# Attention's meta values: one whole-width float32 matmul becomes four half-width float32r matmuls on split values

## The chip, the cores and the metric

The kernel runs on one core of a Trainium2 chip. The metric is the device time of one execution in microseconds (us); the value compared is the median of the runs shown. Engines are named as the profile names them: PE (TensorE, with PEld for its weight loads), DVE (VectorE), ACT (ScalarE), POOL (GpSimd) and SP (SyncE, which here issues all DMAs).

## What is computed

One layer of a mixer for 2064 prompt rows (16 meta tokens and 2048 tokens) and eight decode rows. The part that the change touches is the sliding-window attention of the prompt, for one block of 128 queries:

```python
keys = concat([meta(k), band(kb)])            # 16 meta keys, then 256 keys of two blocks
vals = concat([meta(v), band(vb)])
s = einsum('bnqhgd,bnchd->bnhgqc', q, keys) * HEAD_DIM ** -0.5
prob = softmax(concat([where(mask, s, NEG_BIG), sink_col]))[..., :-1]
o = einsum('bnhgqc,bnchd->bnqhgd', prob, vals)          # 8 heads of 64, 2 key/value heads
att = o * silu(gate)
y = x + concat([att, hgrn]) @ w_out
```

## The kernel before

The program is three stages written one after the other: a recurrent stage (`h_` names), the attention stage (`a_`), and the output projection (`o_`). Each stage writes its engines' programs as generators, and the stages are interleaved by hand at their `yield` points, so the tail of one overlaps the head of the next. The order of instructions on each engine is what the code says; semaphores alone tie the engines together.

The prompt is cut into 17 tiles of 128 rows, tile 0 holding the meta and decode rows. Attention runs over tiles 1 to 16: tiles 2 to 9 in a hardware loop of two tiles a turn, the others written out. Large products are done as three float32r matmuls of high and low halves (`project`, L1827 to L1829; scores, L1856 and L1857). The probabilities times values (`values`, L1881, L1882 and L1885) are plain float32 matmuls.

In one tile, for four pairs of heads j:

- `scores` on PE writes 272 scores a head (16 meta, 256 band); `maxima` on DVE (L1637) masks them and takes the maximum; `exps` on ACT makes `PRB` (band, L1443) and the 16 columns of `PM` (meta, L1445), each with a running sum.
- `turn_p` on PE transposes `PRB` into the PSUM tile `pt` (L1864, L1865), and after the last pair also `PM` (L1867), all eight heads in one 128x128 transpose; `place_p` on ACT copies `pt` to `PTS` (L1455) and, after the last pair, to `PMT` (L1454).
- `values` on PE multiplies `PTS` by `V` into `bank_o`, and after the last pair `PMT` by `VMD` (L1885), a block-diagonal 128x512 matrix: rows of one head's 16 meta values in that head's 64 columns. `VMD` is zeroed by POOL and filled by eight small DMAs (L1276) from `V_meta` once, at the start of the stage.
- `o_norm` on DVE (L1659) divides by the denominators (`denominators`, L1648 to L1653) into `o_nat`; `mix` on POOL multiplies by the gate into `MIX`; SP stores `MIX` to `mixed`.

The last pair of a tile is finished inside the next tile's iteration: PE projects half of the next tile's keys and values (12 matmuls of 256 columns), then does `values(last, 3)` with L1885, then `turn_q` (L1844). On DVE the same place is `denominators(last)`, `gate_plus`, `o_norm(last)`, `place_v`, then the maxima of the first pair. On ACT it is `place_p(last, 3)`, `place_q` and `gate`. In tiles 10 to 14 ACT and DVE also split the weights of the output stage (L2194, L2230) just ahead of that place.

Of the kernel before, what the change touches and what calls it, by code (L numbers as in the profile page):

```python
# [20 lines left out]
F32 = mybir.dt.float32  # L21
# [6 lines left out]
P = 128  # L28
# [1061 lines left out]
def attention_stage(nc, common, before, x_prompt, x_sample, meta_tokens, w_in, norm_w, q_norm_w, k_norm_w, sinks, sinks_rows,  # L1090
# [4 lines left out]
    with ExitStack() as ctx:  # L1095
# [3 lines left out]
        def sem(name):  # L1099
            return nc.alloc_semaphore(name="a_" + name)  # L1100
# [21 lines left out]
        neg_sink = sb("neg_sink", [P, AH])  # L1122
        kss, kvar, krstd = sb("kss", [P, KVH]), sb("kvar", [P, KVH]), sb("krstd", [P, KVH])
        qss, qvar, qrstd = sb("qss", [P, AH]), sb("qvar", [P, AH]), sb("qrstd", [P, AH])
        k_nat = sb("k_nat", [P, KVH * HD])
        v_nat = sb("v_nat", [P, KVH * HD])
# [4 lines left out]
        sq_q = squares("sq_q", [P, HW])  # L1131
        sq_k = squares("sq_k", [P, KVH * HD])
        QS = sb("qs", [P, AH, 2, HD], F32R)
# [3 lines left out]
        V_meta = sb("v_meta", [META, KVH * HD])  # L1137
        VMD = sb("vmd", [P, HW])
        G = [sb(f"g{i}", [P, HW]) for i in range(2)]
# [10 lines left out]
        PRB = [sb(f"prb{i}", [P, 2, 2 * P]) for i in range(2)]  # L1150
        PM = sb("pm", [P, AH, META])
        PTS = sb("pts", [P, 2, 2 * P])
        PMT = sb("pmt", [P, P])
        o_nat = sb("o_nat", [P, HW])
        MIX = sb("mix", [P, HW])


# [16 lines left out]
        sums_added, v_meta_spread = sem("sums_added"), sem("v_meta_spread")  # L1174
        max_begun = sem("max_begun")
        sink_negated, buffers_zeroed = sem("sink_negated"), sem("buffers_zeroed")
        h_loaded = [sem(f"h_loaded{i}") for i in range(2)]
# [15 lines left out]
        s_scored, s_step, s_exped, sp_turned, sp_placed = sem("s_scored"), sem("s_step"), sem("s_exped"), sem("sp_turned"), sem("sp_placed")  # L1193
        s_pv, s_scratch, s_back = sem("s_pv"), sem("s_scratch"), sem("s_back")

# [6 lines left out]
        def heads(ap):  # L1202
            return ap.rearrange("p (h d) -> p h d", d=HD)
# [21 lines left out]
        def sync(sp):  # L1225
# [45 lines left out]
            yield  # L1271
            sp.wait_ge(v_placed, 1)
# [9 lines left out]
            sp.wait_ge(o_normed, 1)  # L1282
            sp.dma_start(sample_o, s_o[:, :]).then_inc(s_scratch, 16)
            sp.wait_ge(s_scratch, 16)
            for kv in range(KVH):
                src = sample_o.rearrange("(b x g) (y d) -> x y b g d", b=NS, x=KVH, y=KVH)[kv, kv]
                dst = s_nat[s_rows, kv * HW // 2:(kv + 1) * HW // 2].rearrange("b (g d) -> b g d", d=HD)
                sp.dma_start(dst, src).then_inc(s_back, 16)
            load_h(tile(0, 3))
# [18 lines left out]
            sp.dma_start(new_win_k, k_nat[:, :]).then_inc(rest_stored, 16)  # L1308
            sp.dma_start(new_win_v, v_nat[:, :]).then_inc(rest_stored, 16)
# [6 lines left out]
        def gpsimd(pool):  # L1316
# [29 lines left out]
            def mix(t):  # L1346

                pool.wait_ge(o_normed, t.n + 1)
                pool.wait_ge(g_ready, t.n + 1)
                wait(pool, mix_stored, 16 * t.n)  # L1350
                pool.tensor_tensor(MIX[:, :], o_nat[:, :], G[t.slot][:, :], ALU.mult).then_inc(mix_done, 1)

# [9 lines left out]
            yield  # L1362
            pool.memset(VMD[:, :], 0.0)
            pool.memset(QZ[:, :], 0.0)
# [27 lines left out]
        def scalar(act):  # L1392
# [37 lines left out]
            def place_q(t, a):  # L1430
                act.wait_ge(q_turned, 2 * (t.n - 1) + a + 1)
                wait(act, scored, 4 * (t.n - 1))
                act.activation(QT[:, 4 * a:4 * a + 4, :].rearrange("p h t -> p (h t)"), bank_t[:, :], ACT.Copy).then_inc(q_placed, 1)
# [134 lines left out]
        def vector(dve):  # L1568
# [72 lines left out]
            def sink_add(t):  # L1641
                dve.wait_ge(m_ready, 4 * t.n)
                dve.tensor_tensor(sink_in[:, :], sink[:, :], neg_m[:, :], ALU.add).then_inc(sink_added, 1)

            def denominators(t):
                dve.wait_ge(sink_exped, t.n)
                dve.wait_ge(exped, 4 * t.n)
                dve.tensor_tensor(den[:, :], row_sum[:, :], sink_e[:, :], ALU.add).then_inc(sums_added, 1)  # L1648
                dve.wait_ge(sums_added, t.n)
                dve.tensor_tensor(den[:, :], den[:, :], row_sum_meta[:, :], ALU.add).then_inc(den_done, 1)  # L1650
                dve.wait_ge(den_done, t.n)
                wait(dve, o_normed, t.n)
                dve.reciprocal(rden[:, :], den[:, :]).then_inc(rden_done, 1)  # L1653

            def o_norm(t):
                dve.wait_ge(o_ready, t.n)
                dve.wait_ge(rden_done, t.n)
                wait(dve, mix_done, t.n)
                dve.tensor_tensor(heads(o_nat[:, :]), heads(bank_o[:, :]), rden[:, :].unsqueeze(2).to_broadcast([P, AH, HD]),  # L1659
                                  ALU.mult).then_inc(o_normed, 1)  # L1660

            def place_v(t):

                dve.wait_ge(v_copied, t.n + 1)
                wait(dve, pv_done, 4 * (t.n - 1))
                if first_tile(t):
                    dve.tensor_copy(V_meta[:, :], v_nat_0[0:META, :])
                dve.tensor_copy(V[t.slot][:, :], vals(t)).then_inc(v_placed, 1)
# [69 lines left out]
            def iteration(t0, t1, t2, last, mask, tail=True, ahead=True, more=True):  # L1738
                if tail:
                    denominators(last)  # L1740
                gate_plus(t0)
                if tail:
# [23 lines left out]

            dve.wait_ge(s_back, 32)
            dve.wait_ge(g_ready, 1)
# [7 lines left out]
            last, t0, end = tile(0, TILES - 3), tile(0, TILES - 2), tile(0, TILES - 1)  # L1776
            denominators(last)
            gate_plus(t0)
            o_norm(last)
# [17 lines left out]
            gate_mul(t0)  # L1797
            denominators(t0)
            gate_plus(end)
            o_norm(t0)  # L1800
# [13 lines left out]
            yield  # L1814
            denominators(end)
            o_norm(end)
            yield

        def tensor(pe):
# [40 lines left out]
            def turn_p(t, j):  # L1860
# [101 lines left out]
            project(t2, kv_bank(t2), 2, range(0, 4))  # L1962
            pe.wait_ge(v_meta_spread, AH * 16)
            values(t1, 0)
# [621 lines left out]
```

## Time and profile before

| what | value |
|---|---|
| median of 3 runs (lowest, highest) | 1209.45 us (1209.21, 1210.47) |
| time of the profiled execution | 1214.57 us |
| its span | 1212.7 us |
| PE busy | 1170.2 us (96%) |
| DVE, ACT, POOL busy | 627.7, 396.3, 266.5 us |
| chain that ended last, share of PE | 87% |

The span is what the profiler saw between the first and the last instruction; the time of that execution is a little longer. A row of the timeline gives the start, the length and the line of an instruction, or of several merged ones. Matmuls are pipelined: the length of a matmul overlaps the next one, so what one of them costs is read from start to start, not from its length.

### The profile page before, as it was taken

The page shows a single profiled execution, that of the slowest core. Times are in us where ns is not written, and L with a number is a line of the kernel's source. Part 1 is how long each engine was busy: PE and PEld are TensorE (multiplying, and loading weights), DVE is VectorE, ACT ScalarE, POOL GpSimd, SP SyncE. Part 2 cuts the span into 40 slices and gives each one's busy share as a digit, 9 for nine tenths or more (in the row PEclk, how much of TensorE's full clock was granted, in tenths as well). Part 3 has the DMA queues.
Part 4 walks back from the last instruction along what each step waited for, and adds up shares of the span by engine and source line. Part 5 has one row for each costly group of instructions (what it writes and reads, how often), then busy time and mean ns, then how long its engine had stood idle before and what let it go on. Part 6 is the DMA issues. An engine that isn't in the chain of part 4 may idle for free.

```text
span 1212.7 us, 25603 instructions
## 1 busy us (share of the span) xinstructions
PE 1170.2 (96%) x9462; PEld 970.8 (80%) x9462; DVE 627.7 (52%) x1687; ACT 396.3 (33%) x1178; POOL 266.5 (22%) x273
## 2 busy tenths in 40 slices
PE   6999999999999999999698999999999998999999
PEld 5787888788888878877577888888888887888887
DVE  6656555555555555558625554555566663222221
ACT  6411222222222222224114555555565652000110
POOL 0003332233233323224302232223223220000000
PEclk9989999999999999999888999999999999999999
DMA  8532111111111111127114312111111122334341
GB/s 271 174 105 88 47 48 57 61 61 61 61 61 61 61 61 61 45 87 258 45 52 142 122 43 78 52 43 62 68 45 45 44 105 71 125 130 148 112 139 37
DMA packets 47273, 104.07 MB, mean 86 GB/s; under 512 B 5024, under 2 KB 17824, under 8 KB 47200
## 3 DMA queue, kind: packets, MB, share of 16 engines
q1 hardware_dynamic: 47216, 103.31, 24.2%
q8 instruction: 35, 0.57, 0.2%
q14 instruction: 22, 0.18, 0.0%
HBM read 66.04 MB, written 38.26 MB: 86 GB/s over the span
## 4 chain that ended last, share of the span: by engine, by line
PE 87%; DVE 4%; ACT 3%; issue 3%; DMA 2%; POOL 0%; SPq 0%; DVEq 0%; POOLq 0%; ACTq 0%
PE h_bank_a L873 5%; PE h_bank_b L873 5%; PE o_bank L2283 5%; PE o_bank L2285 5%; PE o_bank L2284 5%; PE h_bank_b L875 5%; PE h_bank_b L874 5%; PE h_bank_a L875 5%; PE h_bank_a L874 5%; PE h_bank_t L857 3%; PE a_bank_a L1827 3%; PE a_bank_a L1828 3%; PE a_bank_a L1829 3%; PE a_bank_b L1827 3%; PE a_bank_b L1828 2%
## 5 line engine op out<-in xcount | busy, mean ns | idle before, releaser
L336 POOL TENSOR_TENSOR h_lv<-h_lv,h_tt 128x256 f32<-128x256 f32 x96 | 85.6, 891 | 270.1 <-PE h_near_b L899 91.8
L591 DVE TENSOR_TENSOR h_lv<-h_lv,h_tt 128x256 f32<-128x256 f32 x96 | 41.1, 428 | 140.1 <-PE h_near_a L899 67.7
L2283 PE MATMUL o_bank<-o_w_hi,o_m_hi 128*128 128x512 f32 x272 | 109.8, 404 | 0.0
L2285 PE MATMUL o_bank<-o_w_hi,o_m_lo 128*128 128x512 f32 x272 | 106.8, 393 | 0.0
L873 PE MATMUL h_bank_b<-h_w_hi,h_h_hi 128*128 128x512 f32 x256 | 106.4, 416 | 0.1
L2284 PE MATMUL o_bank<-o_w_lo,o_m_hi 128*128 128x512 f32 x272 | 106.4, 391 | 0.0
L873 PE MATMUL h_bank_a<-h_w_hi,h_h_hi 128*128 128x512 f32 x256 | 104.5, 408 | 0.0
L875 PE MATMUL h_bank_b<-h_w_hi,h_h_lo 128*128 128x512 f32 x256 | 100.7, 393 | 0.0
L874 PE MATMUL h_bank_b<-h_w_lo,h_h_hi 128*128 128x512 f32 x256 | 100.3, 392 | 0.0
L875 PE MATMUL h_bank_a<-h_w_hi,h_h_lo 128*128 128x512 f32 x256 | 100.2, 391 | 0.0
L874 PE MATMUL h_bank_a<-h_w_lo,h_h_hi 128*128 128x512 f32 x256 | 99.9, 390 | 0.0
L1637 DVE CUSTOM_DVE_ANT_0 a_sm<-a_sc,a_hidden,a_neg_sink 128x272 f32<-128x272 f32 x128 | 59.1, 499 | 77.1 <-PE a_sc L1857 77.1
L2238 DVE TENSOR_TENSOR o_y<-o_bank,o_x 128x512 f32<-128x512 f32 (+1 forms) x34 | 23.4, 690 | 130.2 <-PE o_bank L2285 130.2
L1443 ACT ACTIVATE a_prb<-a_sm,a_neg_m 128x256 f32<-128x256 f32 x128 | 64.4, 503 | 71.1 <-DVE a_neg_m L1637 71.0
L1827 PE MATMUL a_bank_a<-a_w_hi,a_h_hi 128*128 128x512 f32 (+1 forms) x208 | 78.4, 377 | 0.0
L1828 PE MATMUL a_bank_a<-a_w_lo,a_h_hi 128*128 128x512 f32 (+1 forms) x208 | 75.1, 361 | 0.0
L1829 PE MATMUL a_bank_a<-a_w_hi,a_h_lo 128*128 128x512 f32 (+1 forms) x208 | 74.8, 359 | 0.0
L1827 PE MATMUL a_bank_b<-a_w_hi,a_h_hi 128*128 128x512 f32 (+1 forms) x200 | 74.2, 371 | 0.1
L2187 ACT ACTIVATE o_m_hi<-o_bank 128x512 fp32r<-128x512 f32 x34 | 20.3, 598 | 165.0 <-PE o_bank L2273 165.0
L1828 PE MATMUL a_bank_b<-a_w_lo,a_h_hi 128*128 128x512 f32 (+1 forms) x200 | 71.8, 359 | 0.0
L1829 PE MATMUL a_bank_b<-a_w_hi,a_h_lo 128*128 128x512 f32 (+1 forms) x200 | 71.7, 359 | 0.0
L1623 DVE RECIPROCAL a_g_exp<-a_g_exp 128x128 f32<-128x128 f32 x68 | 62.0, 936 | 0.0
(274 smaller groups left out, 2727.8 us busy)
## 6 DMA issues: line engine op xcount, KB each, us to landing
h_split<-h_h_hi SPq DMA_DIRECT2D x17, 512.0 KB, 3.3
h_split<-h_h_lo SPq DMA_DIRECT2D x17, 512.0 KB, 4.1
a_h_hi<-h_split SPq DMA_DIRECT2D x17, 512.0 KB, 3.5
a_h_lo<-h_split SPq DMA_DIRECT2D x17, 512.0 KB, 4.4
h_x<-x_prompt SPq DMA_DIRECT2D x16, 512.0 KB, 3.4
o_m<-mixed SPq DMA_DIRECT2D x16, 512.0 KB, 4.9
o_x<-x_prompt SPq DMA_DIRECT2D x16, 512.0 KB, 4.3
y_prompt<-o_y SPq DMA_DIRECT2D x16, 512.0 KB, 3.0
```

The lines of the kernel that those rows point to most:

```text
L336: ins = pool.tensor_tensor(new[:, :, 0, :], old[:, :, 0, :], right.unsqueeze(2).to_broadcast([P, HW // (2 * b), b]), ALU.mult)
L873: pe.matmul(out[:, :], h_hi[t.slot][:, k, :], hi, start=(k == 0), stop=False)
L874: pe.matmul(out[:, :], h_hi[t.slot][:, k, :], lo, start=False, stop=False)
L875: ins = pe.matmul(out[:, :], h_lo[t.slot][:, k, :], hi, start=False, stop=(k == KT - 1))
L1443: act.activation(PRB[j % 2][:, i, :], SM[j % 2][:, i, META:KEYS], ACT.Exp, bias=neg_m[:, h:h + 1], scale=-1.0, accum_out=row_sum[:, h:h + 1])
L1623: dve.reciprocal(g_exp[:, c], g_exp[:, c]).then_inc(g_recip, 1)
L1827: pe.matmul(out[:, 0:w], h_hi[t.slot][:, k, :], hi, start=(k == 0), stop=False)
L1828: pe.matmul(out[:, 0:w], h_hi[t.slot][:, k, :], lo, start=False, stop=False)
L1829: ins = pe.matmul(out[:, 0:w], h_lo[t.slot][:, k, :], hi, start=False, stop=(k == KT - 1))
L2283: pe.matmul(out, hi, w_hi[a][:, k, :], start=(k == 0), stop=False)
L2284: pe.matmul(out, hi, w_lo[a][:, k, :], start=False, stop=False)
L2285: ins = pe.matmul(out, lo, w_hi[a][:, k, :], start=False, stop=(k == KT - 1))
```

## The change

The meta product is done in float32r on halves. The meta values are split once into a high half `v_meta_hi` and a rest `v_meta_lo` (they lie in `QT` until that is first used). The probabilities of the meta keys are laid out in `PM` twice for each key/value head: rows 0 to 63 of the transposed `PMT` hold the high half of four heads' probabilities, rows 64 to 127 the rest. `VMH` holds the high values under both, `VML` (64 rows) the low values under the first. So for each key/value head one matmul over 128 rows gives high times high and rest times high, and one over 64 rows gives high times low; each writes 256 columns.

For this `exps` writes every meta probability twice, so its sum is twice as large and `denominators` takes half of it; `turn_p` transposes two blocks in place of one; `place_p` copies `PTS` first and then two blocks of `PMT`, rounding them; a new step on DVE, `meta_low`, subtracts the rounded half from `pt` in rows 64 to 127; `values` waits for it (`pm_split`). The values are spread by 24 DMAs in place of 8. Apart from this `o_norm` writes into `MIX` and `mix` multiplies there in place, `o_nat` is gone, and some small tiles and `k_nat` share memory with `QS`, for which `new_win_k` is stored earlier and the last `q_split` waits for that store.

```diff
             def exps(t, j):
-                    ins = act.activation(PM[:, h, :], SM[j % 2][:, i, 0:META], ACT.Exp, bias=neg_m[:, h:h + 1], scale=-1.0,
+                    meta = SM[j % 2][:, i, 0:META].unsqueeze(1).to_broadcast([P, 2, META])
+                    ins = act.activation(PM[:, h // 4, :, h % 4, :], meta, ACT.Exp, bias=neg_m[:, h:h + 1], scale=-1.0,
                                          accum_out=row_sum_meta[:, h:h + 1])
...
             def place_p(t, j):
+                act.activation(PTS[:, :, :], pt[:, :, 0:2 * P], ACT.Copy).then_inc(p_placed, 1)
                 if j == 3:
-                    act.activation(PMT[:, :], pt[:, 0, 2 * P:3 * P], ACT.Copy)
-                act.activation(PTS[:, :, :], pt[:, :, 0:2 * P], ACT.Copy).then_inc(p_placed, 1)
+                    act.activation(PMT[:, :, :], pt[:, :, 2 * P:3 * P], ACT.Copy).then_inc(pm_split, 1)
...
+            def meta_low(t):
+
+                dve.wait_ge(pm_split, 2 * t.n - 1)
+                dve.tensor_tensor(PMT[64:P, :, :], pt[64:P, :, 2 * P:3 * P], PMT[64:P, :, :].bitcast(F32), ALU.subtract).then_inc(pm_split, 1)
+
...
             def turn_p(t, j):
                 if j == 3:
-                    ins = pe.transpose(pt[:, 0, 2 * P:3 * P], PM[:, :, :].rearrange("p h k -> p (h k)"), ident[:, :])
+                    for kv in range(KVH):
+                        ins = pe.transpose(pt[:, kv, 2 * P:3 * P], PM[:, kv, :, :, :].rearrange("p c g k -> p (c g k)"), ident[:, :])
...
             def values(t, j):
                 if j == 3:
-                    pe.matmul(bank_o[:, :], PMT[:, :], VMD[:, :], start=False, stop=True).then_inc(o_ready, 1)
+                    pe.wait_ge(pm_split, 2 * t.n)
+                    for kv in range(KVH):
+                        out = bank_o[:, kv * HW // 2:(kv + 1) * HW // 2]
+                        pe.matmul(out, PMT[:, kv, :], VMH[:, kv, :], start=False, stop=False)
+                        ins = pe.matmul(out, PMT[0:64, kv, :], VML[:, kv, :], start=False, stop=(kv == 1))
+                    ins.then_inc(o_ready, 1)
...
             for h in range(AH):
-                kv = h // (AH // KVH)
-                sp.dma_start(VMD[h * META:(h + 1) * META, h * HD:(h + 1) * HD], V_meta[:, kv * HD:(kv + 1) * HD]).then_inc(v_meta_spread, 16)
+                kv, g = h // (AH // KVH), h % (AH // KVH)
+                for copy in range(2):
+                    at = (copy * 4 + g) * META
+                    c, source = slice(g * HD, (g + 1) * HD), slice(kv * HD, (kv + 1) * HD)
+                    sp.dma_start(VMH[at:at + META, kv, c].bitcast(F32), v_meta_hi[:, source].bitcast(F32)).then_inc(v_meta_spread, 16)
+                    if copy == 0:
+                        sp.dma_start(VML[at:at + META, kv, c].bitcast(F32), v_meta_lo[:, source].bitcast(F32)).then_inc(v_meta_spread, 16)
...
+            sp.wait_ge(k_normed, TILES)
+            sp.dma_start(new_win_k, k_nat[:, :]).then_inc(rest_stored, 16)
             store_mixed(tile(0, TILES - 2))
...
-                pool.tensor_tensor(MIX[:, :], o_nat[:, :], G[t.slot][:, :], ALU.mult).then_inc(mix_done, 1)
+                pool.tensor_tensor(MIX[:, :], MIX[:, :], G[t.slot][:, :], ALU.mult).then_inc(mix_done, 1)
```

On PE, at the end of a tile (one that is written out), before, with the projection of the next tile ahead and `turn_q` behind:

```order
L1829 MATMUL a_bank_a<-a_w_hi_122,a_h_lo_132 128x256
L1881 MATMUL a_bank_o<-a_v_155,a_pts 128x64 [waits a_p_placed]
L1882 MATMUL a_bank_o<-a_v_156,a_pts 128x64
L1881 MATMUL a_bank_o<-a_v_155,a_pts 128x64
L1882 MATMUL a_bank_o<-a_v_156,a_pts 128x64
L1885 MATMUL a_bank_o<-a_vmd,a_pmt 128x512
L1844 MATMUL a_bank_t<-c_ident,a_qs 128x128 [waits a_q_low,a_q_placed]
```

And the same place of the changed kernel:

```order
L1854 MATMUL a_bank_a<-a_w_hi_122,a_h_lo_132 128x256
L1907 MATMUL a_bank_o<-a_v_155,a_pts 128x64 [waits a_p_placed]
L1908 MATMUL a_bank_o<-a_v_156,a_pts 128x64
L1907 MATMUL a_bank_o<-a_v_155,a_pts 128x64
L1908 MATMUL a_bank_o<-a_v_156,a_pts 128x64
L1914 MATMUL a_bank_o<-a_vmh,a_pmt 128x256 [waits a_pm_split]
L1915 MATMUL a_bank_o<-a_vml,a_pmt 128x256
L1914 MATMUL a_bank_o<-a_vmh,a_pmt 128x256
L1915 MATMUL a_bank_o<-a_vml,a_pmt 128x256
L1869 MATMUL a_bank_t<-c_ident,a_qs 128x128 [waits a_q_low,a_q_placed]
```

One matmul has become four, which alternate between 128 rows (`a_vmh`) and 64 rows (`a_vml`) of the array, and the first of them has a wait of its own.

On DVE, at the same place in a tile in which the output stage's weights are split (`o_w_lo`), the changed kernel has:

```order
L2261 TENSOR_TENSOR o_w_lo_198<-o_raw_197,o_w_hi_196 128x512 [waits w_high] x3
L1666 TENSOR_TENSOR a_den<-a_row_sum,a_sink_e 128x8 [waits a_exped,a_sink_exped]
L1669 SCALAR_TENSOR_TENSOR a_den<-a_row_sum_meta,a_den 128x8 [waits a_sums_added]
L1672 RECIPROCAL a_rden<-a_den 128x8 [waits a_o_normed,a_den_done]
L1661 TENSOR_TENSOR a_pmt<-a_pt,a_pmt 64x256 [waits a_pm_split]
L1629 TENSOR_SCALAR a_g_exp<-a_g_exp 128x512 [waits a_g_copied]
L1678 TENSOR_TENSOR a_mix<-a_bank_o,a_rden 128x512 [waits a_mix_stored,a_rden_done,a_o_ready]
```

The row on `a_pmt` is new, and stands behind the denominators and ahead of the gate; the last row waited for `a_mix_done` and wrote `a_o_nat` before.

## Rows read from the trace of the kernel before

**Rows 1.** The page, its head.

```profile
span 1212.7 us, 25603 instructions
```

**Rows 2.** Busy time by stretch, two attention tiles: length, PE, PEld, DVE, ACT, POOL, PEclk, DMA, GB/s.

```profile
850.00:900.00 50.00, 49.64 (x320) 43.33 (x319) 30.75 (x85) 29.22 (x99) 13.79 (x11) 1.00 0.15 54
```

**Rows 3.** Timeline of PE, the end of a tile: start, length, line, output<-inputs, rows*columns, shape.

```profile
849.97 1.08 PE L1885 MATMUL a_bank_o<-a_vmd,a_pmt 128*128 128x512 f32 x2
850.88 0.60 PE L1844 MATMUL a_bank_t<-c_ident,a_qs 128*128 128x128 f32 x4
851.24 0.36 PE L1827 MATMUL a_bank_b<-a_w_hi,a_h_hi 128*128 128x256 f32 x1
851.44 0.28 PE L1828 MATMUL a_bank_b<-a_w_lo,a_h_hi 128*128 128x256 f32 x1
851.56 0.28 PE L1829 MATMUL a_bank_b<-a_w_hi,a_h_lo 128*128 128x256 f32 x1
```

**Rows 4.** Timeline of PE, the transpose of the meta probabilities.

```profile
870.90 0.27 PE L1867 MATMUL a_pt<-c_ident,a_pm 128*128 128x128 f32 x1
871.01 0.62 PE L1844 MATMUL a_bank_t<-c_ident,a_qs 128*128 128x128 f32 x4
```

**Rows 5.** Timeline of PE, 128 and 16 rows in turn (16 such, until 634.72).

```profile
629.32 0.43 PE L1955 MATMUL a_bank_o<-a_vw,a_pz 128*64 128x128 f32 x2
629.68 0.43 PE L1956 MATMUL a_bank_o<-a_vm,a_pzm 16*64 16x128 f32 x2
630.04 0.43 PE L1955 MATMUL a_bank_o<-a_vw,a_pz 128*64 128x128 f32 x2
```

**Rows 6.** Busy time by stretch, the place of rows 5.

```profile
629.00:632.00 3.00, 3.00 (x18) 1.49 (x16) 0.00 (x0) 0.00 (x0) 0.00 (x0) 1.00 0.00 0
```

**Rows 7.** Timeline of PE, the same shape with 128 rows throughout.

```profile
563.59 0.39 PE L920 MATMUL h_bank_o<-h_s,h_lv 128*128 128x128 f32 x2
563.81 0.39 PE L921 MATMUL h_bank_o<-h_v,h_a 128*128 128x128 f32 x2
```

**Rows 8.** Timeline of PE, a 64-row and a 128-row transpose behind a projection.

```profile
625.32 0.39 PE L1829 MATMUL a_bank_b<-a_w_hi,a_h_lo 128*128 128x512 f32 x1
625.64 0.27 PE L1948 MATMUL a_pt<-c_ident,a_s_p 64*128 64x64 f32 x1
...
988.53 0.40 PE L1829 MATMUL a_bank_a<-a_w_hi,a_h_lo 128*128 128x512 f32 x1
988.77 0.60 PE L1837 MATMUL a_bank_t<-c_ident,a_ks 128*128 128x128 f32 x4
```

**Rows 9.** Waits (total, times, longest), then ACT copies by line (ns minimum/median/maximum).

```profile
PE a_pt L1864 <- ACT a_pm L1445: 8.3, 16, 3.5
...
L1454 ACT ACTIVATE a_pmt<-a_pt x16: 256/278/278, 656.4 to 1012.4; 128x128 f32<-128x128 f32 x16
...
L1455 ACT ACTIVATE a_pts<-a_pt x64: 576/597/602, 639.7 to 1012.6; 128x512 f32<-128x512 f32 x64
```

**Rows 10.** Timelines of ACT, DVE and PE, the end of tile 14; then a DVE subtraction.

```profile
967.00 0.26 ACT L1454 ACTIVATE a_pmt<-a_pt 128x128 f32<-128x128 f32 x1
...
968.46 0.20 DVE L1653 RECIPROCAL a_rden<-a_den 128x8 f32<-128x8 f32 x1
...
968.73 1.08 PE L1885 MATMUL a_bank_o<-a_vmd,a_pmt 128*128 128x512 f32 x2
...
975.38 0.43 DVE L1591 TENSOR_TENSOR a_ks<-a_k_nat,a_ks 128x256 fp32r<-128x256 f32 x1
```

**Rows 11.** Timeline of PE, the end of tile 15.

```profile
991.61 0.43 PE L1881 MATMUL a_bank_o<-a_v,a_pts 128*128 128x64 f32 x2 [0.28 <-ACT a_pts L1455]
```

**Rows 12.** Timelines of SP and PE, the spreading of the meta values and tile 2's projection.

```profile
584.77 5.48 SPq L1276 DMA_DIRECT2D a_vmd<-a_v_meta  x8
...
615.24 0.58 PE L1827 MATMUL a_bank_a<-a_w_hi,a_h_hi 128*128 128x256 f32 x1
```

**Rows 13.** Timeline of PE, its wait after the last attention tile.

```profile
1031.30 1.11 PE L2273 MATMUL o_bank<-c_ident,o_m 128*128 128x128 f32 x4 [5.35 <-DMA o_m<-mixed]
```

More of the change, by code:

```diff
@@ L1132, in attention_stage @@
         sq_k = squares("sq_k", [P, KVH * HD])
+        k_nat = squares("k_nat", [P, KVH * HD])
+        kss, kvar, krstd = squares("kss", [P, KVH]), squares("kvar", [P, KVH]), squares("krstd", [P, KVH])
+        qss, qvar, qrstd = squares("qss", [P, AH]), squares("qvar", [P, AH]), squares("qrstd", [P, AH])
         QS = sb("qs", [P, AH, 2, HD], F32R)
@@ L1136, in attention_stage @@
         V = [sb(f"v{i}", [P, KVH * HD]) for i in range(2)]
-        V_meta = sb("v_meta", [META, KVH * HD])
-        VMD = sb("vmd", [P, HW])
+        VMH = sb("vmh", [P, KVH, HW // 2], F32R)
+        VML = sb("vml", [64, KVH, HW // 2], F32R)
+        v_meta_hi, v_meta_lo = QT[0:META, 0, :], QT[0:META, 1, :]
         G = [sb(f"g{i}", [P, HW]) for i in range(2)]
@@ L1150, in attention_stage @@
         PRB = [sb(f"prb{i}", [P, 2, 2 * P]) for i in range(2)]
-        PM = sb("pm", [P, AH, META])
+        PM = sb("pm", [P, KVH, 2, AH // KVH, META])
         PTS = sb("pts", [P, 2, 2 * P])
-        PMT = sb("pmt", [P, P])
-        o_nat = sb("o_nat", [P, HW])
+        PMT = sb("pmt", [P, KVH, P], F32R)
         MIX = sb("mix", [P, HW])
@@ L1175, in attention_stage @@
         max_begun = sem("max_begun")
+        v_meta_split, pm_split = sem("v_meta_split"), sem("pm_split")
         sink_negated, buffers_zeroed = sem("sink_negated"), sem("buffers_zeroed")
@@ L1193, in attention_stage @@
         s_scored, s_step, s_exped, sp_turned, sp_placed = sem("s_scored"), sem("s_step"), sem("s_exped"), sem("sp_turned"), sem("sp_placed")
-        s_pv, s_scratch, s_back = sem("s_pv"), sem("s_scratch"), sem("s_back")
+        s_pv, s_moved = sem("s_pv"), sem("s_moved")
         FIRST, LAST = 2, TILES - 8
@@ L1282, in sync @@
             sp.wait_ge(o_normed, 1)
-            sp.dma_start(sample_o, s_o[:, :]).then_inc(s_scratch, 16)
-            sp.wait_ge(s_scratch, 16)
+            sp.dma_start(sample_o, s_o[:, :]).then_inc(s_moved, 16)
+            sp.wait_ge(s_moved, 16)
             for kv in range(KVH):
@@ L1287, in sync @@
                 dst = s_nat[s_rows, kv * HW // 2:(kv + 1) * HW // 2].rearrange("b (g d) -> b g d", d=HD)
-                sp.dma_start(dst, src).then_inc(s_back, 16)
+                sp.dma_start(dst, src).then_inc(s_moved, 16)
             load_h(tile(0, 3))
@@ L1306, in sync @@
             store_mixed(tile(0, TILES - 1))
-            sp.dma_start(new_win_k, k_nat[:, :]).then_inc(rest_stored, 16)
             sp.dma_start(new_win_v, v_nat[:, :]).then_inc(rest_stored, 16)
@@ L1362, in gpsimd @@
             yield
-            pool.memset(VMD[:, :], 0.0)
+            pool.memset(VMH[:, :, :].bitcast(F32), 0.0)
+            pool.memset(VML[:, :, :].bitcast(F32), 0.0)
             pool.memset(QZ[:, :], 0.0)
@@ L1432, in place_q @@
                 wait(act, scored, 4 * (t.n - 1))
+                if isinstance(t.n, int) and t.n == 1:
+                    act.wait_ge(v_meta_spread, 3 * AH * 16)
                 act.activation(QT[:, 4 * a:4 * a + 4, :].rearrange("p h t -> p (h t)"), bank_t[:, :], ACT.Copy).then_inc(q_placed, 1)
@@ L1611, in q_split @@
                 wait(dve, q_turned, 2 * (t.n - 1))
+                if isinstance(t.n, int) and t.n == TILES - 1:
+                    dve.wait_ge(rest_stored, 3 * 16)
                 dve.tensor_copy(QS[:, :, 0, :], heads(q_nat[:, :])).then_inc(q_high, 1)
@@ L1657, in o_norm @@
                 dve.wait_ge(rden_done, t.n)
-                wait(dve, mix_done, t.n)
-                dve.tensor_tensor(heads(o_nat[:, :]), heads(bank_o[:, :]), rden[:, :].unsqueeze(2).to_broadcast([P, AH, HD]),
+                wait(dve, mix_stored, 16 * t.n)
+                dve.tensor_tensor(heads(MIX[:, :]), heads(bank_o[:, :]), rden[:, :].unsqueeze(2).to_broadcast([P, AH, HD]),
                                   ALU.mult).then_inc(o_normed, 1)
@@ L1666, in place_v @@
                 if first_tile(t):
-                    dve.tensor_copy(V_meta[:, :], v_nat_0[0:META, :])
+                    dve.tensor_copy(v_meta_hi, v_nat_0[0:META, :]).then_inc(v_meta_split, 1)
+                    dve.wait_ge(v_meta_split, 1)
+                    dve.tensor_tensor(v_meta_lo, v_nat_0[0:META, :], v_meta_hi.bitcast(F32), ALU.subtract).then_inc(v_meta_split, 1)
                 dve.tensor_copy(V[t.slot][:, :], vals(t)).then_inc(v_placed, 1)
@@ L1740, in iteration @@
                     denominators(last)
+                    meta_low(last)
                 gate_plus(t0)
@@ L1765, in vector @@
             iteration(tile(0, 1), tile(0, 2), tile(0, 3), None, 2, tail=False)
-            dve.wait_ge(s_back, 32)
+            dve.wait_ge(s_moved, 48)
             dve.wait_ge(g_ready, 1)
@@ L1777, in vector @@
             denominators(last)
+            meta_low(last)
             gate_plus(t0)
@@ L1798, in vector @@
             denominators(t0)
+            meta_low(t0)
             gate_plus(end)
@@ L1815, in vector @@
             denominators(end)
+            meta_low(end)
             o_norm(end)
@@ L1962, in tensor @@
             project(t2, kv_bank(t2), 2, range(0, 4))
-            pe.wait_ge(v_meta_spread, AH * 16)
+            pe.wait_ge(v_meta_spread, 3 * AH * 16)
             values(t1, 0)
```

8 lines of the change are left out of this document (2 added, 6 removed).

## The prediction

> **What bounds the kernel now.** I read the page first, for the span of the profiled execution and for which engine fills it [rows 1]: PE is busy for 96% of it. A mean over stages can mislead, so I went next to the stretches of the attention stage. Over 50 us, two tiles, PE works 49.64 us at a granted clock of 1.00, the 2.4 GHz level, while DVE works 30.75, ACT 29.22 and POOL 13.79 [rows 2]. A tile takes as long as its PE instructions take. What the other engines do counts only where PE waits for them, and the list of waits shows one such place in the steady state: the first transposes of a tile wait for the exponentials of the first pair, 16 times, 8.3 us in all, the longest early in the stage [rows 9]. Behind the last tile PE waits 5.35 us for a load that comes only after that tile's output was normed, mixed, stored and read back [rows 13]. That wait begins and ends after the meta matmul of tile 16, with fixed work in between, so what is won or lost on PE up to there passes through to the end. The change is therefore costed on PE's timeline, from start to start, and then looked through for waits.
>
> **What goes on PE.** L1885 starts at 849.97 and the transposes behind it at 850.88: 0.91 us a tile [rows 3].
>
> **What comes on PE, the matmuls.** Four float32r matmuls of 256 columns. The projection has such matmuls: 0.12 from start to start (851.44 to 851.56), and 0.20 for the first one behind plain float32 work (851.24 to 851.44) [rows 3]. The new ones also stand behind plain float32 work (L1882), so by columns alone they cost 0.20 + 3 x 0.12 = 0.56.
>
> **What comes on PE, the change of rows.** Two of the four use 64 of the array's rows, the two others and all around them 128. That makes four changes of height in a tile: down, up, down, and up again to the transposes. The kernel before has no float32r matmul over 64 rows, so I bound the price of a change. Three places are near. The decode part alternates 128 and 16 rows with 128 columns: 0.36 for each [rows 5], at a clock of 1.00 [rows 6]; the same work at one height takes 0.22 [rows 7]. That is 0.14 for each change, and PEld is busy there only 1.49 of 3 us, against 43.33 of 50 in the steady tiles [rows 2, 6], so weights are no longer loaded under the matmul ahead. A 64-row transpose behind a 512-column projection starts 0.32 after it, a 128-row one 0.24: 0.08 for a change [rows 8]. A price of nothing would need the loads to stay hidden for float32r, which no row excludes. I take 0.11, between the two places that show a price: the second has the right height and the right number of weight columns (128), the first has the change inside a chain, as here. Four changes: 0.44, so the four matmuls cost 1.00.
>
> The Trainium skill has the rule for this, in "TensorEngine Tiling (Array Packing)", section Key Properties: a change of tiling mode, other than a change of tile within a mode, drains the engine. The stretch above agrees, with its 0.14. The Trainium skill also gives parts from which a size can be estimated ("TensorE: Matmul & The Clock Gate", Step-by-step and LDWEIGHTS): some 128 cycles until the last column has left the array, and columns divided by 1.2 GHz for a weight load, which together is an estimate of 0.16 a change; by it the four matmuls would cost 1.20 and the kernel would end at about 1216.4.
>
> **What comes on PE, the rest.** One more transpose of a 128x128 block: 0.11 (870.90 to 871.01) [rows 4]. The exponentials write 32 columns in place of 16. ACT copies 128 columns in 278 ns and 512 in 597 [rows 9], so 0.83 ns a column, 13 ns for each of the two in a pair; the first pair of a tile is the one PE waits for, so 0.03 a tile. Those of the later pairs lie under projections of 12 matmuls and cost nothing; without that cover they would cost 0.03 for each pair.
>
> Sum for a tile: -0.91 + 1.00 + 0.11 + 0.03 = +0.23; for 16 tiles +3.7 us.
>
> **The new wait.** The first of the four now waits for ACT's copy of `PMT`, which comes after `PTS`, and then for DVE's `meta_low`. Behind it on PE's queue stand the four matmuls, `turn_q` and all of the next tile. ACT has 12 projection matmuls and eight value matmuls of cover. DVE has less, since it splits the output weights there in tiles 10 to 14. The tightest is tile 14: the reciprocal ends at 968.66; a subtraction of 128x256 takes 0.43, so `meta_low` ends near 969.1; PE is there at 968.73 before and 0.11 later after the change, 968.84 [rows 10]. That is a stall of some 0.3 us, once; in the other tiles the reciprocal ends earlier against the matmul, and I put the stall at nothing there. The bounds are 0 and 0.3 us for each of the five tiles. Denominators and gate on DVE wait for nothing new: the gate's input comes from ACT after `PMT`.
>
> Against this, `PTS` is now copied ahead of `PMT`. In tile 15 PE waits 0.28 us for `PTS` [rows 11]; it gets it earlier by at most the length of the other copy, 0.28 [rows 9], less 0.11 for the second transpose, so between nothing and 0.17 is given back; I take 0.1.
>
> **The start of the stage.** 24 spreading DMAs stand in SP's queue in place of 8. The eight take 5.48 us from 584.77 [rows 12], so 24 take 16.4; with one more zeroing on POOL ahead of them they end near 602. Behind them in the queue is the load of tile 2's rows, which PE needs at 615.24 [rows 12]. Thirteen microseconds cover issue and landing; the cost is nothing, and without that cover each DMA would cost 0.7 us. The matmuls that read the spread values come later still, and so does the first use of `QT`. The split of the values adds one 16-row subtraction on DVE, once.
>
> **Moved and in place.** The store of `new_win_k` moves from behind the last tile to a place where SP otherwise waits for tile 15's mix; the last `q_split` waits for it, a projection and two pairs of scores later. The norm writes `MIX` and so waits for the store of the tile before, which was issued nearly a tile earlier. POOL's multiplication has the same size. All of these: nothing, between -0.3 us (64 KB less ahead of the loads at the end) and +0.3.
>
> **Sum.** 3.7 + 0.3 - 0.1 - 0.1 for the moved store = 3.8 us. The profiled execution took 1214.57 us, 1.9 more than its span and 5.1 more than the median of the runs; I predict 1218.4 for a profiled one of the same kind, and for the median 1209.45 + 3.8 = **1213.2 us**. With 0.08 and 0.14 for a change of rows the tile sum is +0.11 and +0.35, so the likeliest case by itself reaches from 1211.2 to 1215.1.
>
> **The rivals.**
>
> *The changes of height cost nothing* (the change saves what its columns say). For it: weight loads run under float32r matmuls everywhere in rows 3, and none of the rows with a price is float32r over 64 rows. Against it: rows 5 and rows 8 show a price with every such change. Then a tile gives 0.56 - 0.91 + 0.11 + 0.03 = -0.21, 16 tiles -3.4, and the time is 1206.1. It decides from below 0.05 us for a change, where the sum is nothing; a gain of more than 0.2% needs less than 0.015.
>
> *A change costs more than any row shows.* In rows 5 the weights have 64 columns, here 128, and a load that is no longer hidden takes longer with them. At 0.20 a change the tile sum is 0.56 + 0.80 - 0.77 = +0.59 and the time 1218.9.
>
> *`meta_low` is late in many tiles.* If DVE's new step stalls PE by 0.3 us in all five tiles with weight splitting, 1.2 more, the time is 1214.4; in all 16, 1217.7. Against it: only tile 14 shows so little room.
>
> *The start is delayed.* The 16 further DMAs put the load of tile 2's rows back by up to 11 us (16 x 0.69). If that were not covered, the time would be up to 1224; it decides only if issue and landing take over 13 us, and no load among the rows comes near that.
>
> **How the numbers follow.** A measurement of this kernel can tell about 0.2%, 2.4 us, from no change: the bounds are 1207.0 and 1211.9. Chances: the forecast 0.52, of which 0.11 lie below 1211.9; no price 0.22, of which 0.02 above 1207.0; dearer changes 0.13; a late `meta_low` 0.09; a late start 0.02; anything else 0.02, within the bounds. Faster 0.20, same 0.15, slower 0.65. The range reaches down to the case without a price and up short of the dearest: 1205.8 to 1217.5.
>
> **What would show it.** In the changed kernel's PE timeline the end of a tile should read: about 1.0 us from the first `a_vmh` matmul to the transposes, with 0.23 from start to start at a change of height where the projection has 0.12, and PEld idle before each. If these are 0.12, the first rival holds and the tile gets shorter by 0.2 us. The matmuls on `a_pm` should be two, 0.11 apart. In the list of waits a new one of PE for DVE's `a_pmt` should be short and appear in tile 14 alone; if it appears in most tiles, the third rival holds. The load of tile 2's rows should be issued near 602 with no wait on PE at its first projection. The wait behind the last tile should stay near 5.3 us; if it shrinks or grows by more than 0.5, the sum for the moved store was wrong.

## The result, and the profile after

| what | before | changed |
|---|---|---|
| median of 7 runs (lowest, highest) | 1212.25 us (1209.21, 1214.42) | 1217.75 us (1216.13, 1221.89) |
| time of the profiled execution | 1214.57 us | 1218.17 us |

The ratio is 1.0054, with a 95% interval from 1.0035 to 1.0073: the change makes the kernel slower by about 0.54%, 6.5 us (the two medians alone lie 5.5 apart). The forecast had the direction, and 3.8 us of loss in place of 6.5. The median of before is 1212.25 us over seven runs; the three of them against which the forecast was made have 1209.45. The measured 1217.75 lies just above the range given (1217.5). The forecast of 1218.4 for a profiled execution came within 0.2 us of the 1218.17 of this one, but by luck: the loss was 2.7 us larger than forecast, and this execution lost less time ahead of the attention tiles than that of before, as the next rows show.

The head of the page of the changed kernel, and of its busy times, answers to [rows 1]: the span is only 3.6 us longer.

```profile
span 1216.3 us, 25747 instructions
...
PE 1174.4 (97%) x9510; PEld 976.3 (80%) x9510; DVE 634.7 (52%) x1704; ACT 399.1 (33%) x1178; POOL 266.5 (22%) x274
```

That is less than 6.5, since the changed kernel's execution came to its first attention tile 2.86 us earlier (653.17 us against 656.03 in the rows further down). The granted clock ahead of the tiles was not the same in the two. One window there, first of the kernel before, then of the changed one (length, busy time of PE, PEld, DVE, ACT and POOL, granted clock, DMA share, GB/s):

```profile
604.00:609.00 5.00, 5.00 (x19) 4.01 (x18) 3.79 (x11) 0.00 (x0) 1.01 (x1) 0.66 0.00 0
```

```profile
604.00:609.00 5.00, 5.00 (x27) 4.21 (x26) 3.79 (x10) 0.00 (x0) 1.01 (x1) 1.00 0.26 107
```

In the profiled execution of before the granted clock is 0.66 in this stretch (and again from 614 to 619), so part of it ran at the lower level of 1.2 GHz; in that of the changed kernel it is 1.00, the 2.4 GHz level. So two whole executions can't be compared to a microsecond by their spans. From the first tile on this is different: from the first to the last of the rows below the granted clock is 1.00 in both. I therefore measure each kernel from the transposes of the meta probabilities in tile 1 to those in tile 16, a stretch of 15 tiles. PE's timeline of before, then of the changed kernel, first and last such transpose, with those around tile 14 between them:

```profile
656.03 0.27 PE L1867 MATMUL a_pt<-c_ident,a_pm 128*128 128x128 f32 x1
...
942.11 0.27 PE L1867 MATMUL a_pt<-c_ident,a_pm 128*128 128x128 f32 x1
965.85 0.27 PE L1867 MATMUL a_pt<-c_ident,a_pm 128*128 128x128 f32 x1
990.49 0.27 PE L1867 MATMUL a_pt<-c_ident,a_pm 128*128 128x128 f32 x1
1012.09 0.27 PE L1867 MATMUL a_pt<-c_ident,a_pm 128*128 128x128 f32 x1
```

```profile
653.17 0.38 PE L1893 MATMUL a_pt<-c_ident,a_pm 128*128 128x128 f32 x2
...
944.23 0.38 PE L1893 MATMUL a_pt<-c_ident,a_pm 128*128 128x128 f32 x2
968.40 0.38 PE L1893 MATMUL a_pt<-c_ident,a_pm 128*128 128x128 f32 x2
993.97 0.38 PE L1893 MATMUL a_pt<-c_ident,a_pm 128*128 128x128 f32 x2
1015.84 0.38 PE L1893 MATMUL a_pt<-c_ident,a_pm 128*128 128x128 f32 x2
```

The stretch was 1012.09 - 656.03 = 356.06 us and is now 362.67: 6.61 us more, which is the loss of the ratio. From there to the end of the span the two differ little, 200.6 and 200.5 us. A plain tile goes from 23.74 (942.11 to 965.85) to 24.17, 0.43 more; the next one, in which tile 14 ends, from 24.64 to 25.57, 0.93 more. So the loss is some 0.4 us in each tile (0.27 to 0.48 over all of them) and 0.5 us more once.

Where it lies in a tile shows on PE's timeline at the place of [rows 3], and on that of PEld (the weight loads):

```profile
850.26 0.39 PE L1908 MATMUL a_bank_o<-a_v,a_pts 128*128 128x64 f32 x2
850.46 0.36 PE L1914 MATMUL a_bank_o<-a_vmh,a_pmt 128*128 128x256 f32 x1
850.75 0.38 PE L1915 MATMUL a_bank_o<-a_vml,a_pmt 64*128 64x256 f32 x1
851.06 0.39 PE L1914 MATMUL a_bank_o<-a_vmh,a_pmt 128*128 128x256 f32 x1
851.38 0.38 PE L1915 MATMUL a_bank_o<-a_vml,a_pmt 64*128 64x256 f32 x1
851.69 0.66 PE L1869 MATMUL a_bank_t<-c_ident,a_qs 128*128 128x128 f32 x4
852.10 0.36 PE L1852 MATMUL a_bank_b<-a_w_hi,a_h_hi 128*128 128x256 f32 x1
```

```profile
850.75 0.18 PEld L1915 LDWEIGHTS a_bank_o<-a_vml,a_pmt 64*128 64x128 f32 x1
851.06 0.19 PEld L1914 LDWEIGHTS a_bank_o<-a_vmh,a_pmt 128*128 128x128 f32 x1
851.38 0.18 PEld L1915 LDWEIGHTS a_bank_o<-a_vml,a_pmt 64*128 64x128 f32 x1
851.69 0.14 PEld L1869 LDWEIGHTS a_bank_t<-c_ident,a_qs 128*128 128x128 f32 x1
```

The four meta matmuls take 851.69 - 850.46 = 1.23 us where L1885 took 0.91 [rows 3] and the forecast had 1.00; the transposes behind take 0.41 (to 852.10) in place of 0.36. From start to start the matmuls are 0.29 to 0.32 apart. The second view shows what goes with it: each of these weight loads begins when its own matmul does, none ahead of it.

### The profile page after: what moved, and what is told of

The parts are those of the page before. It is cut to its first block, busy times and chain, and to the rows that moved or that the text cites. A ratio compares the mean times of both kernels' runs of the same rounds, so it can differ in the third digit from the quotient of the medians.

```text
span 1216.3 us, 25747 instructions
## 1 busy us (share of the span) xinstructions
PE 1174.4 (97%) x9510; PEld 976.3 (80%) x9510; DVE 634.7 (52%) x1704; ACT 399.1 (33%) x1178; POOL 266.5 (22%) x274
## 4 chain that ended last, share of the span: by engine, by line
PE 88%; DVE 3%; ACT 3%; issue 3%; DMA 2%; POOL 0%; SPq 0%; DVEq 0%; POOLq 0%; ACTq 0%
PE h_bank_a L873 5%; PE h_bank_b L873 5%; PE o_bank L2314 5%; PE o_bank L2316 5%; PE o_bank L2315 5%; PE h_bank_b L875 5%; PE h_bank_b L874 5%; PE h_bank_a L875 5%; PE h_bank_a L874 5%; PE h_bank_t L857 3%; PE a_bank_a L1852 3%; PE a_bank_a L1853 3%; PE a_bank_a L1854 3%; PE a_bank_b L1852 2%; PE a_bank_b L1854 2%
```

## The experiments

Each kernel is compared with the kernel before in interleaved runs. The stretch of 15 tiles is read as above, from two rows of each trace.

| kernel | median, us | ratio to before (95%) | four meta matmuls, us | 15 tiles, us |
|---|---|---|---|---|
| before | 1210.89 | | 0.91 | 356.06 |
| changed, again | 1217.54 | 1.0063 (1.0049 to 1.0077) | 1.23 | 362.65 |
| full rows | 1206.16 | 0.9967 (0.9955 to 0.9979) | 0.56 | 351.93 |
| grouped | 1211.30 | 1.0002 (0.9990 to 1.0014) | 0.84 | 356.94 |
| in place alone | 1212.06 | 1.0006 (0.9996 to 1.0015) | 0.91 | 356.11 |
| full rows, low half first | 1206.68 | 0.9964 (0.9950 to 0.9978) | 0.56 | 351.47 |
| 96 rows | 1205.71 | 0.9955 (0.9941 to 0.9970) | 0.57 | 352.11 |

The last two ran in a second set, in which the kernel before had 1210.95 us. A further kernel, the meta copy first, has a single run and stands at the end.

**The changed kernel again**, as the scale.

> The changed kernel once more, unaltered, as the scale for the other three. If its loss is real, and not one of this or that run's clock at the start, it lies 3 to 8 us (0.3 to 0.7%) above the kernel before, a tile again takes 1.23 us from its first meta matmul to the transposes behind, and tiles 1 to 16 together take some 6.6 us more than in the kernel before. If the loss was the runs' scatter, the ratio goes to 1.000 to 1.002.

It came out at 1.0063, 1.23 us and 362.65 us. The loss is that of the program.

**Full rows.** The low matmul reads all 128 rows, the lower 64 of them against zeros, which changes nothing in the output.

```diff
-        VML = sb("vml", [64, KVH, HW // 2], F32R)
+        VML = sb("vml", [P, KVH, HW // 2], F32R)
...
-                        ins = pe.matmul(out, PMT[0:64, kv, :], VML[:, kv, :], start=False, stop=(kv == 1))
+                        ins = pe.matmul(out, PMT[:, kv, :], VML[:, kv, :], start=False, stop=(kv == 1))
```

> VML gets zeros in rows 64 to 127, and the low matmul reads all 128 rows of PMT: the same four matmuls and columns, and no change of the array's height. Theory 1 (each change of height costs about 0.19 us, since the next weight load waits for the matmul before it): the four matmuls fall from 1.23 to about 0.56 us, the transposes behind them from 0.41 to 0.36, a tile is 0.7 us shorter, and the kernel 11.5 us (0.9%) faster than the changed kernel, which is 0.4% faster than the kernel before. Rival A (a float32r matmul with this mask of wait or these operands takes 0.3 us whatever its height): no change against the changed kernel, 0.5% slower than before. Rival B (half of the price is the load of the weights): the four take about 0.9, and the kernel comes out beside the kernel before.

PE's timeline and PEld's of this kernel, the same place in an earlier tile:

```profile
842.39 0.36 PE L1914 MATMUL a_bank_o<-a_vmh,a_pmt 128*128 128x256 f32 x1
842.59 0.28 PE L1915 MATMUL a_bank_o<-a_vml,a_pmt 128*128 128x256 f32 x1
842.71 0.28 PE L1914 MATMUL a_bank_o<-a_vmh,a_pmt 128*128 128x256 f32 x1
842.83 0.28 PE L1915 MATMUL a_bank_o<-a_vml,a_pmt 128*128 128x256 f32 x1
842.95 0.60 PE L1869 MATMUL a_bank_t<-c_ident,a_qs 128*128 128x128 f32 x4
843.30 0.36 PE L1852 MATMUL a_bank_b<-a_w_hi,a_h_hi 128*128 128x256 f32 x1
```

```profile
842.47 0.19 PEld L1915 LDWEIGHTS a_bank_o<-a_vml,a_pmt 128*128 128x128 f32 x1
```

The four take 0.56 us, the transposes 0.35, and the weights of the matmul at 842.59 are loaded from 842.47 on, 0.12 ahead of it and under its predecessor. The same number of matmuls, of columns and of weight loads; only the height differs, and the kernel goes from 0.5% slower than before to 0.33% faster. Rivals A and B fall.

**Grouped.** Both high matmuls, then both low ones: two changes of height in place of four, and the 64-row matmuls stay.

```diff
                         pe.matmul(out, PMT[:, kv, :], VMH[:, kv, :], start=False, stop=False)
+                    for kv in range(KVH):
+                        out = bank_o[:, kv * HW // 2:(kv + 1) * HW // 2]
                         ins = pe.matmul(out, PMT[0:64, kv, :], VML[:, kv, :], start=False, stop=(kv == 1))
```

> The same four matmuls in the order high, high, low, low: two changes of height instead of four, 64 rows still. Theory 1 (the price is one of the change): start to start about 0.12 between the two high and 0.12 between the two low ones, 0.3 at the change, the four take about 0.85 us, and the kernel is 6 us (0.5%) faster than the changed one, beside the kernel before. Rival (a 64-row matmul itself is dear, or each matmul here takes 0.3): the four still take 1.2 us and the time is that of the changed kernel.

PE's timeline of this kernel, in windows so narrow that each of the four matmuls has a row of its own:

```profile
846.16 0.36 PE L1914 MATMUL a_bank_o<-a_vmh,a_pmt 128*128 128x256 f32 x1
846.36 0.28 PE L1914 MATMUL a_bank_o<-a_vmh,a_pmt 128*128 128x256 f32 x1
846.57 0.38 PE L1917 MATMUL a_bank_o<-a_vml,a_pmt 64*128 64x256 f32 x1
846.79 0.28 PE L1917 MATMUL a_bank_o<-a_vml,a_pmt 64*128 64x256 f32 x1
847.00 0.66 PE L1869 MATMUL a_bank_t<-c_ident,a_qs 128*128 128x128 f32 x4
847.41 0.36 PE L1852 MATMUL a_bank_b<-a_w_hi,a_h_hi 128*128 128x256 f32 x1
```

The four take 0.84 us, and the transposes again 0.41. Against the full rows that is 0.28 + 0.06 for two changes, 0.17 each; in the changed kernel 0.67 + 0.06 for four, 0.18 each. The price goes with the number of changes, not with the number of 64-row matmuls, of which both kernels have two.

The total came as expected, its parts did not. The two low matmuls are not 0.12 apart but 0.22, and the step at the change is 0.21, not 0.3. So a change is paid in two steps: the one up to the first matmul of the new height is 0.09 longer (846.36 to 846.57, against 0.12 with full rows), and the one behind that matmul 0.10 longer. Together that is 0.19 for the change among float32r matmuls. The change up to the plain float32 transposes costs less: 0.09 in the step up to them (846.79 to 847.00) and 0.06 in the transposes, 0.14 in all (0.084 + 0.058 unrounded). For the changed kernel, three changes at 0.19 and one at 0.14 come to 0.71 a tile, and its tile is 0.72 longer than one with full rows (24.17 against 23.45).

**In place alone.** The kernel before, with the norm written to `MIX` and multiplied there.

```diff
-                wait(pool, mix_stored, 16 * t.n)
-                pool.tensor_tensor(MIX[:, :], o_nat[:, :], G[t.slot][:, :], ALU.mult).then_inc(mix_done, 1)
+                pool.tensor_tensor(MIX[:, :], MIX[:, :], G[t.slot][:, :], ALU.mult).then_inc(mix_done, 1)
...
-                wait(dve, mix_done, t.n)
-                dve.tensor_tensor(heads(o_nat[:, :]), heads(bank_o[:, :]), rden[:, :].unsqueeze(2).to_broadcast([P, AH, HD]),
+                wait(dve, mix_stored, 16 * t.n)
+                dve.tensor_tensor(heads(MIX[:, :]), heads(bank_o[:, :]), rden[:, :].unsqueeze(2).to_broadcast([P, AH, HD]),
```

> The kernel before with one part of the change alone: the mixed rows normed in place (VectorE writes MIX after waiting for the store, GpSimd multiplies it in place). My theory gives this part nothing: within 0.1% of the kernel before, tile lengths the same to 0.05 us. Rival (VectorE's wait for the store of the tile before holds up what is queued behind the norm, so the part has a share in the loss): slower by 0.1 to 0.4%, with TensorE idle in front of work that VectorE releases.

The 15 tiles take 356.11 us against 356.06, and the interval of the ratio holds 1. This part costs nothing that can be measured.

**The low half first.** In the kernel with full rows, `meta_low` is issued ahead of `denominators`, in all four places.

```diff
-                    denominators(last)
                     meta_low(last)
+                    denominators(last)
```

> The kernel with full rows, and in it meta_low is issued ahead of the denominators in all four places. Theory (in tile 14 alone VectorE is late: TensorE waits there some 0.5 us for the low half, behind the three short instructions of the denominators): tile 14 goes from 24.83 to about 24.4 us, TensorE waits nowhere for the low half, the other tiles stay within 0.05 us, and the kernel is 0.3 to 0.5 us faster than with full rows alone, near 1205.7 on the scale on which that has 1206.2 (less than a ratio can tell; the trace can). Rival (what tile 14 waits for is ScalarE's copy of the probabilities, or the reciprocals come late for the norm instead): tile 14 stays at 24.8, or the stall moves to another instruction.

To see what it removes, first the end of tile 14 in the changed kernel, on DVE's timeline and on PE's:

```profile
969.40 1.28 DVE L2261 TENSOR_TENSOR o_w_lo<-o_raw,o_w_hi 128x512 fp32r<-128x512 f32 x2
...
970.99 0.20 DVE L1672 RECIPROCAL a_rden<-a_den 128x8 f32<-128x8 f32 x1
971.23 0.43 DVE L1661 TENSOR_TENSOR a_pmt<-a_pt,a_pmt 64x256 fp32r<-64x256 f32 x1
```

```profile
971.11 0.39 PE L1908 MATMUL a_bank_o<-a_v,a_pts 128*128 128x64 f32 x2
971.71 0.39 PE L1914 MATMUL a_bank_o<-a_vmh,a_pmt 128*128 128x256 f32 x1 [0.21 <-DVE a_pmt L1661]
```

VectorE comes from splitting output weights, does the three short instructions of the denominators, and writes the low half at 971.66; TensorE starts 0.60 after L1908 where 0.20 is usual (850.26 to 850.46). With the low half first, DVE's timeline and PE's:

```profile
962.10 0.43 DVE L1661 TENSOR_TENSOR a_pmt<-a_pt,a_pmt 64x256 fp32r<-64x256 f32 x1
962.56 0.17 DVE L1666 TENSOR_TENSOR a_den<-a_row_sum,a_sink_e 128x8 f32<-128x8 f32 x1
```

```profile
962.50 0.39 PE L1908 MATMUL a_bank_o<-a_v,a_pts 128*128 128x64 f32 x2
962.70 0.36 PE L1914 MATMUL a_bank_o<-a_vmh,a_pmt 128*128 128x256 f32 x1
```

The step of 0.20 is back, and the 15 tiles take 351.47 in place of 351.93: 0.46 us, all in the interval of tile 14 (24.83 to 24.35). The whole-run ratios of the two kernels, 0.9967 and 0.9964, can't tell this apart.

**96 rows.** The changed kernel's low matmul over 96 rows, the last 32 of them zeros.

```diff
-        VML = sb("vml", [64, KVH, HW // 2], F32R)
+        VML = sb("vml", [P, KVH, HW // 2], F32R)
...
-                        ins = pe.matmul(out, PMT[0:64, kv, :], VML[:, kv, :], start=False, stop=(kv == 1))
+                        ins = pe.matmul(out, PMT[0:96, kv, :], VML[0:96, kv, :], start=False, stop=(kv == 1))
```

> The changed kernel with the low matmul over 96 rows of PMT and VML (rows 64 to 95 of VML zero): fewer than 128 rows, but not half of the array. Theory a (the price is paid whenever a matmul has another number of rows than the one before): four meta matmuls again 1.2 us, time as the changed kernel, 0.5% slower than the kernel before. Theory b (the price is that of the array's half-height tiles alone, and 96 rows count as the full array): the four take 0.56 us, and the time is that of the full rows, 0.3 to 0.4% faster than the kernel before.

PE's timeline of this kernel:

```profile
844.10 0.36 PE L1914 MATMUL a_bank_o<-a_vmh,a_pmt 128*128 128x256 f32 x1
844.30 0.29 PE L1915 MATMUL a_bank_o<-a_vml,a_pmt 96*128 96x256 f32 x1
844.42 0.29 PE L1914 MATMUL a_bank_o<-a_vmh,a_pmt 128*128 128x256 f32 x1
844.55 0.28 PE L1915 MATMUL a_bank_o<-a_vml,a_pmt 96*128 96x256 f32 x1
844.67 0.28 PE L1869 MATMUL a_bank_t<-c_ident,a_qs 128*128 128x128 f32 x1
```

Changing between 128 and 96 rows costs 0.01 us at most: 0.12 to 0.13 from start to start, and 352.11 us for the 15 tiles against 351.93 with full rows. So the price is not paid for every change in the number of rows; of the two heights tried beside 128, it comes with 64 alone.

**The meta copy first.** In the kernel with full rows, ACT copies `PMT` ahead of the last `PTS` again, and `meta_low` waits for `p_placed` in place of the first count of `pm_split`.

```diff
+                if j == 3:
+                    act.activation(PMT[:, :, :], pt[:, :, 2 * P:3 * P], ACT.Copy).then_inc(pm_split, 1)
                 act.activation(PTS[:, :, :], pt[:, :, 0:2 * P], ACT.Copy).then_inc(p_placed, 1)
-                if j == 3:
-                    act.activation(PMT[:, :, :], pt[:, :, 2 * P:3 * P], ACT.Copy).then_inc(pm_split, 1)
```

> The kernel with full rows, and in it ScalarE copies PMT ahead of the last PTS of a tile again, as in the kernel before (VectorE's low half then waits for both copies, so that the two engines don't read one bank at once). My sum gave the order with PTS first 0.1 us over all 16 tiles: TensorE's wait for the last PTS grows by up to 0.4 us in tiles 13 and 14, where ScalarE is late, and by nothing elsewhere; the span grows by 0.1 to 0.8 us. Rival: the last PTS is late in many tiles, and the span grows by 16 times 0.1 to 0.4 = 2 to 6 us.

PE's timeline of this kernel at the place of [rows 11]:

```profile
985.09 0.43 PE L1907 MATMUL a_bank_o<-a_v,a_pts 128*128 128x64 f32 x2 [0.50 <-ACT a_pts L1466]
```

The wait for `PTS` is 0.50 us here and 0.22 in the kernel with full rows, once: in the list of waits both have two such waits, 0.7 and 0.4 us in all. So this wait grew by 0.28 us, in tile 15 and not in tiles 13 and 14 as expected. Tile 15 is 0.24 longer for it (21.44 against 21.20), but the 15 tiles together only 0.05 (351.98 against 351.93), and the rival of 2 to 6 us falls. The single run's span (1206.0 us against 1203.7) is not used, since the stretch ahead of the tiles scatters by more than that.

## Why the prediction was right in direction and wrong in size

**What bounds the kernel** held. PE is busy 97% of the span, and what was added to its timeline in 15 tiles (6.61 us) is what the runs lost (6.5).

**The columns** held: with the height left alone the four take the 0.20 + 3 x 0.12 = 0.56 that the forecast gave them by columns, and the second transpose of the meta probabilities starts 0.11 behind the first (a row of two is 0.38 long, one alone 0.27).

**The step that failed** is the price of a change of height: "I take 0.11, between the two places that show a price". It measured 0.17 to 0.18 in the mean, 0.19 among float32r matmuls and 0.14 at the transposes. Four changes cost 0.72 a tile in place of 0.44, and 16 x 0.28 = 4.5 us too little was put down for the kernel.

Both places gave less than the change costs here, and the rows show in what they differ. The 0.08 of [rows 8] is the step up to the changed matmul alone; the grouped kernel shows 0.09 there and 0.10 more in the step behind, a step that the prediction did not read. The 0.14 of [rows 5] holds both steps, but of plain float32 matmuls with 64 weight columns. The change to the plain float32 transposes costs the same 0.14 here, those among float32r matmuls more. In each of the three cases the price is about the length of one weight load: 0.13 in [rows 5] (the row below), 0.14 at the transposes and 0.18 to 0.19 for the float32r matmuls (PEld's rows of the changed kernel above). This fits what the prediction said under the rival of dearer changes, that a load which is no longer hidden takes longer with more columns. No run varied the load alone, so it is not shown that the load sets the price.

```profile
629.32 0.13 PEld L1955 LDWEIGHTS a_bank_o<-a_vw,a_pz 128*64 128x64 f32 x1 [0.35 <-issue]
```

What the trace does show is that at a change the load begins only with its own matmul, while at one height it begins 0.12 us ahead of it. As a difference to before, the measured 6.5 us lies between the 3.8 of the forecast and the 9.4 of that rival at 0.20 a change (1218.9 - 1209.45), which had a chance of 0.13.

The Trainium skill was nearer than the prediction's rows: the estimate from "TensorE: Matmul & The Clock Gate" (Step-by-step and LDWEIGHTS), 0.16 a change, 1.20 us for the four and 1216.4 - 1209.45 = 7.0 us for the kernel, stands against 0.17 to 0.18, 1.23 and 6.5. In part this is luck: of the estimate's 0.16 the weight load is 0.11 (128 columns at 1.2 GHz), and PEld shows 0.18 to 0.19 for the float32r loads. The Trainium skill's page "TensorEngine Tiling (Array Packing)", section Tiling Modes, lists 128, 64 and 32 rows to a tile and no 96. The experiment in which 96 rows cost nothing agrees with this, if a matmul over 96 rows runs in the mode of 128, which no run here shows by itself.

**The exponentials** were put at 0.03 a tile. They cost nothing that shows: the wait of the first transposes was 8.3 us over 16 tiles [rows 9] and is 8.4 in the list of waits of the changed kernel:

```profile
PE a_pt L1889 <- ACT a_pm L1456: 8.4, 16, 3.5
...
PE o_bank L2304 <- DMA o_m<-mixed: 4.8, 1, 4.8
```

The parts of a tile now add up to +0.32 (1.23 - 0.91) + 0.05 + 0.11 = +0.48, and the tile is 0.43 longer; the 0.05 given back lies in several smaller steps that I have not followed.

**The wait for the low half** came in tile 14 alone, as said, and cost 0.5 us of the tile's length in place of 0.3; 0.40 of it lie at the meta matmul itself (0.60 in place of 0.20), and 0.06 in the next wait for exponentials (0.24 in place of 0.18). The 0.3 took PE to be 0.11 later there. Counted from the first transpose of the meta probabilities, PE was at 2.88 us before (965.85 to 968.73) and would have been at 2.91 in the changed kernel (968.40 to 971.31), 0.03 later. The rest are the short steps from the reciprocal to `meta_low` and from its end (971.66) to PE (971.71), which the sum left out.

**PTS first**: the wait of tile 15 went from 0.28 [rows 11] to 0.22 in the changed kernel, 0.06 us given back in place of 0.1.

**The start** held. The 24 spreading DMAs are issued from 585.34 to 601.06, the load of tile 2's rows at 601.10 (forecast: near 602), and PE does not wait at its first projection. SP's queue:

```profile
585.34 0.60 SPq L1281 DMA_DIRECT2D a_vmh<-a_qt  x1
...
600.47 0.59 SPq L1281 DMA_DIRECT2D a_vmh<-a_qt  x1
601.10 0.58 SPq L1230 DMA_DIRECT2D a_h_hi<-h_split  x1
```

**The moved store** was to give 0.1 us. In the changed kernel the wait behind the last tile went from 5.35 [rows 13] to 4.8, more than the 0.5 that was to prove the term wrong. But it is 4.6 to 4.8 in the three kernels with 64-row matmuls, and 5.1 to 5.4 in all the others, whether the store is moved in them (full rows, 5.4) or not (in place alone, 5.4). So the wait is no test of the moved store, since both of its ends moved. Counted from the first meta matmul of tile 16, PE comes to it at 7.85 us, where that was 7.46: the four matmuls and the transposes behind them take longer. The load that ends it is issued 3.62 us after the tile's store, where that was 3.68, so the moved store gives 0.06 at most. And the load is under way for 5.42 us, where that was 5.80; it is 5.2 to 5.4 in the three kernels with 64-row matmuls and 5.6 to 6.0 in the six others, and 0.2 apart in two executions of one kernel. Why it landed sooner stays open.

**Together**, the forecast's 3.8 us, mended by what was measured: + 4.5 (changes of height) + 0.2 (tile 14) + 0.1 (moved store) - 0.5 (exponentials, 16 x 0.03) - 0.8 (the smaller steps, 16 x 0.05) - 0.5 (wait behind the last tile) = 6.8 us, against 6.5 by the ratio and, in the traces, 6.6 over the 15 tiles and -0.15 behind them.

## What to carry to other kernels

In this kernel a matmul over 64 rows between matmuls over all rows saved no time by its fewer rows and cost the changes of height. In such a place, pad its operands with zero rows to the height of its neighbours (here 0.72 us a tile, 0.9% of the kernel), and where that can't be done put the matmuls of one height together, since the price is paid per change. When the trace has no row for a price, the two nearest rows that show one are not its bounds: here both lay below it, one because the price was read from the step up to the change and not from the step behind it too. A merged row of two matmuls can hide such a step. And compare a stretch at one granted clock, not two spans, when a kernel's early part scatters by some microseconds.

## What the runs showed of the hardware

- A change between 128 and 64 rows costs 0.19 us among float32r matmuls of 256 columns with 128 weight columns (0.09 in the step up to the changed matmul, 0.10 in the step behind it), and some 0.14 from such a matmul to plain float32 transposes. At it the weight load starts with its matmul, not 0.12 us ahead.
- A change between 128 and 96 rows costs 0.01 us at most (0.12 to 0.13 from start to start), though fewer rows are read.
- Four float32r matmuls of 256 columns take 0.56 us where one plain float32 matmul of 512 columns, recorded as two, takes 0.91. With that saving, and a second transpose of 0.11, the version with full rows is 0.33% faster than the kernel before (ratio 0.9967, 0.9955 to 0.9979).
